# A gated merge's second gate in the second round: two plain column products, or one run of seven block products placed behind the branch products

## The edit

In round 1 the second gate (`C_GF`) becomes a run of seven products. Its weights are loaded behind those of the branches; TensorE does the first gate's two granules, then the two branch granules, then the run. The token sums keep their places in the first four granules of the round, now those of the first gate and the branches, and the last `t_lo` moves to the end of them. From the first branch granule of round 1 on, three granules ahead are split instead of two. The mixing of round 1 comes behind the run's additions, with no split between its two blocks.

```diff
@@ the order of the granules
-        (seven_slot if i >= 2 else column_slot)(w_in, C_GF + 2 * P * i)
+        if i != 1:
+            (seven_slot if i >= 2 else column_slot)(w_in, C_GF + 2 * P * i)
         slot([lambda st, j=j: whole(KD)(st)[:, :, j * P:(j + 1) * P] for j in range(2)],
...
+        if i == 1:
+            seven_slot(w_in, C_GF + 2 * P * i)
@@ which granules are split ahead
-            if g < br_first[2]:
+            if g < runs[0] - 2:
                 return [g + AHEAD]
-            return [a for a in ([g + AHEAD] if g == br_first[2] else []) + [g + AHEAD + 1] if a < G_OUT + AHEAD]
+            return [a for a in ([g + AHEAD] if g == runs[0] - 2 else []) + [g + AHEAD + 1] if a < G_OUT + AHEAD]
@@ ScalarE, round 1
-                        act.wait_ge(used, g + n + 1)
-                        act.wait_ge(mix_step, 3 * 2 * c - (1 if n % 2 else 4))
-                        gate_tanh_of(c, n, GATE_BANKS[n])
+                        if n < 2:
+                            act.wait_ge(used, g + n + 1)
+                            act.wait_ge(mix_step, 3 * 2 * c - (1 if n % 2 else 4))
+                            gate_tanh_of(c, n, GATE_BANKS[n])
                         for m, n_steps in BR_T_HI_AT[n]:
                             take_t_hi(m, n_steps, 0)
-                    g += 4
+                    hi_ahead(g + 4)
+                    keep_first(g + 4)
+                    for n in range(5, 8):
+                        hi_ahead(g + n)
+                    gate_tanh_pair(1, 2)
@@ VectorE
+            def lo_and_sums(g):
+                lo_ahead(g)
+                lo_ahead(g + 1)
+                run_sums(g, 0)
+                run_sums(g, 1)
+                lo_ahead(g + 2)
+                run_sums(g, 2)
+                run_sums(g, 3)
+                run_sums(g, 4)
+                lo_ahead(g + 3)
...
+                elif c == 1:
+                    for n in range(4):
+                        lo_ahead(g + n)
+                        for step in BR_T_STEPS_AT[n]:
+                            token_sums(step, 0)
+                        for m, count in BR_T_LO_AT[n]:
+                            take_t_lo(m, count, 0)
+                    lo_and_sums(g + 4)
...
-                    lo_ahead(g + j)
-                    if c == 1 and j == 0:
-                        take_t_lo(3, 4, 0)
-                    dve.wait_ge(used, g + j + 1)
+                    if c != 1:
+                        lo_ahead(g + j)
+                        dve.wait_ge(used, g + j + 1)
+                    else:
+                        dve.wait_ge(used, g + 8)
@@ TensorE
                 if c == 1:
-                    for n in range(4):
+                    for n in range(2):
                         z_columns(g0 + n, GATE_BANKS[n], (gate_tanh, 4 * c + n + 1))
+                    g0 -= 2
...
+                if c == 1:
+                    in_seven(br_first[c] + 4)
@@ constants
-BR_RUN, BR_RUNS = (6, 4, 5, 7), 4
+BR_RUN, BR_RUNS = (6, 4, 5, 7), 5
-BR_T_LO_AT = ((), (), ((2, 1), (0, 2), (1, 3)), ())
+BR_T_LO_AT = ((), (), ((2, 1), (0, 2), (1, 3)), ((3, 4),))
```

More of the change, by code:

```diff
@@ L778, in gate_tanh_pair @@
             def gate_tanh_pair(c, n):
-                act.wait_ge(up_step, UP_STEPS * (2 * (c - 2) + n // 2 + 1))
+                act.wait_ge(up_step, UP_STEPS * (2 * (c - 2) + n // 2 + 2))
                 for m in range(n, n + 2):
@@ L809, in _ @@
                     b = 2 * c + j
[L810 to L813, removed]
+                    if c != 1:
+                        hi_ahead(g + j)
+                        if c >= 2 and j == 0:
+                            gate_tanh_pair(c, 2)
+                        act.wait_ge(used, g + j + 1)
                     act.wait_ge(mix_step, 3 * b + 3)
@@ L1287, in run_sums @@
                     if g < G_FFN:
-                        dve.wait_ge(gate_tanh, 8 + 2 * i)
+                        dve.wait_ge(gate_tanh, 6 + 2 * i)
                     elif g in ffn_first:
@@ L1352, in _ @@
                 if c >= 2:
[L1353 to L1363, removed]
-                else:
-                    if c == 1:
-                        for n in range(4):
[L1367 to L1371, removed]
+                    lo_and_sums(g)
+                    lo_and_sums(g + 4)
+                    g += 8
+                elif c == 1:
[5 more added lines that the diff above has]
+                            take_t_lo(m, count, 0)
+                    lo_and_sums(g + 4)
+                else:
                     g += 4
```

## The computation

```python
z = h @ w_in[l] + b_in[l]
# gm, gf: the last two blocks of D_MODEL columns of z
mix = jax.nn.sigmoid(gm) * (y_m @ w_br_mlstm[l]) + jax.nn.sigmoid(gf) * (y_f @ w_br_fox[l])
x = x + mix @ w_out[l]
```

## Where the time went without the edit

| what | value |
|---|---|
| time, median of 3 | 761.53 us (761.28 to 761.6) |
| profiled execution: time, span | 761.63 us, 759.9 us |
| busy: TensorE, VectorE, ScalarE | 98%, 70%, 41% of the span |
| mean granted clock of TensorE | 0.997 |
| first gate matmul of round 1 | starts at 264.13 us |
| first branch matmul of round 2 | starts at 320.06 us |
| VectorE, one split of a whole granule | 1.22 us |
| VectorE, four weight sums of a run | 306.54 to 309.15 us |
| VectorE, five additions of a run's products | 0.42 + 0.41 and, after a split, 0.68 + 1.02 us |

### One profiled run, no edit

How to read it: one execution, slowest core, us unless ns; L and a number is a source line. 1 busy time by engine, 2 the same in 40 slices (tenths; PEclk the granted TensorE clock), 3 DMA queues, 4 the chain that set the end, 5 groups by cost and what they waited for, 6 DMA issues and landing times.

```text
span 759.9 us, 11767 instructions
## 1 busy us (share of the span) xinstructions
PE 747.3 (98%) x4755; PEld 655.7 (86%) x4755; DVE 529.3 (70%) x806; ACT 312.4 (41%) x492; POOL 24.1 (3%) x51
## 2 busy tenths in 40 slices
PE   8999999999999999999999999999999999999996
PEld 7988888888676788899888999999999998888885
DVE  5878734347988587986356799999999998533123
ACT  5553213344555343443335344444444445433111
POOL 4000000011200000000000000000000000000000
PEclk9999999999999999999999999999999999999999
DMA  8533323301111031516511313333332334321302
GB/s 244 146 111 111 111 67 127 111 1 56 57 57 57 15 97 56 166 57 212 201 59 56 111 56 112 111 113 111 105 86 93 106 112 166 111 100 66 111 0 111
DMA packets 61802, 75.25 MB, mean 99 GB/s; under 512 B 3682, under 2 KB 49842, under 8 KB 61748
## 3 DMA queue, kind: packets, MB, share of 16 engines
q1 hardware_dynamic: 61744, 74.50, 30.5%
q10 hardware_dynamic: 4, 0.00, 0.0%
HBM read 72.40 MB, written 2.10 MB: 98 GB/s over the span
## 4 chain that ended last, share of the span: by engine, by line
PE 69%; DVE 2%; issue 1%; ACT 1%; POOLq 0%; POOL 0%; ACTq 0%; DVEq 0%
PE bank L1546 22%; PE bank L1548 21%; PE bank L1547 21%; PE bank L1809 1%; PE bank L1771 1%; PE bank L1792 1%; DVE w_lo L943 1%; ACT w_hi L584 0%; DVE t_lo L1323 0%; PE bank L1778 0%; PE bank L1559 0%; DVE t_sum L1319 0%; PE bank L1775 0%; DVE mix_sum L1393 0%; DVE mix_sum L1388 0%
## 5 line engine op out<-in xcount | busy, mean ns | idle before, releaser
L943 DVE TENSOR_TENSOR w_lo<-stage,w_hi 128x1024 fp32r<-128x1024 f32 (+1 forms) x125 | 139.1, 1122 | 114.3 <-ACT w_hi L584 105.3
L1546 PE MATMUL bank<-hT_hi,w_hi 128*128 128x256 f32 (+1 forms) x588 | 193.9, 330 | 0.7 <-issue 0.4
L1548 PE MATMUL bank<-hT_hi,w_lo 128*128 128x256 f32 (+1 forms) x588 | 191.2, 325 | 0.0
L1547 PE MATMUL bank<-hT_lo,w_hi 128*128 128x256 f32 (+1 forms) x588 | 191.1, 325 | 0.0
L584 ACT ACTIVATE w_hi<-stage 128x1024 fp32r<-128x1024 f32 x126 | 122.9, 977 | 143.1 <-PE bank L1548 134.5
L1546 PEld LDWEIGHTS bank<-hT_hi,w_hi 128*128 128x128 f32 x588 | 111.9, 190 | 9.9 <-issue 1.1
L1548 PEld LDWEIGHTS bank<-hT_hi,w_lo 128*128 128x128 f32 x588 | 111.8, 190 | 9.3
L1547 PEld LDWEIGHTS bank<-hT_lo,w_hi 128*128 128x128 f32 x588 | 111.9, 190 | 8.2
L1546 PE MATMUL bank<-t_hi,w_hi 128*128 128x256 f32 x368 | 104.4, 284 | 2.0 <-DVE w_lo L943 2.0
L1547 PE MATMUL bank<-t_lo,w_hi 128*128 128x256 f32 x368 | 104.1, 283 | 0.0
L1548 PE MATMUL bank<-t_hi,w_lo 128*128 128x256 f32 x368 | 104.1, 283 | 0.0
(11 more groups left out here) (218 smaller groups left out, 1052.4 us busy)
## 6 DMA issues: line engine op xcount, KB each, us to landing
stage<-in_w_in SPq DMA_DIRECT2D x21, 1024.0 KB, 5.2
stage<-in_w_gate SPq DMA_DIRECT2D x11, 1024.0 KB, 5.3
stage<-in_w_up SPq DMA_DIRECT2D x11, 1024.0 KB, 5.3
stage<-in_w_down SPq DMA_DIRECT2D x22, 512.0 KB, 4.5
stage<-in_w_out SPq DMA_DIRECT2D x4, 1024.0 KB, 8.9
x_nat<-in_x SPq DMA_DIRECT2D x4, 512.0 KB, 5.7
stage<-in_w_br_mlstm SPq DMA_DIRECT2D x4, 512.0 KB, 3.4
stage<-in_w_br_fox SPq DMA_DIRECT2D x4, 512.0 KB, 4.5
```

What stands on the lines that cost most here:

```text
L943: dve.tensor_tensor(ring_part(w_lo, g), staged(g), ring_part(w_hi, g).bitcast(F32), ALU.subtract).then_inc(lo_split, 1)
L1546: pe.matmul(o, a_hi, b_hi, start=first, stop=False)
L1547: pe.matmul(o, a_hi, b_lo, start=False, stop=False)
L1548: return pe.matmul(o, a_lo, b_hi, start=False, stop=last)
```

## On the chip

The edit cost 0.74% of the run time.

The changed kernel takes 767.42 us (median of 6 runs, 766.3 to 767.84) against 761.57 us (761.28 to 761.94) for the kernel before, measured beside it: a ratio of 1.0074, 95% interval 1.0063 to 1.0085, or 5.85 us more. The profiled execution took 767.55 us, with a span of 765.8 us against 759.9 us.

A forecast was written before the change was run, and what follows sets the result against it. TensorE was taken to bound the stretch, with VectorE paying: 8.3 us of idling against 3.1, less 0.8 saved, counted 4.4 us slower, taken as 3.9. Predicted 765.4 us, range 762.8 to 767.4.

The forecast's parts named there:

- Matmul time saved: Round 1's second gate: 48 long matmuls (10.9 us) become 84 short ones (10.1 us), taking 0.8 us from TensorE's stream.
- Pauses: Between round 1's gate and round 2's branches, TensorE idles 8.3 us against 3.1: 1 us, 4.9 us, then 0.4 and about 2.
- The discount: On the whole count: VectorE may get there a little sooner, so 3.9 us slower was taken instead of 4.4.
- Later rounds neither lose nor give back: Rounds after the changed stretch keep their order, so no further time is lost or regained there.
- the rival view: Experiments' theory C, on VectorE: the new run's 7 us cannot be borne in any order; no chance given.
- The way to the other side: VectorE's idle pieces absorb the added work, mixing starts at 296 us, done before the fourth split is needed; about 759.5 us.

## Afterwards

### Why the prediction was right in direction, and where its terms missed

**The main cause.** One more run of seven products gives VectorE 6.6 us more work, and its order of work puts that, and round 1's mixing in one piece, ahead of what TensorE waits for. TensorE's pauses between round 1's first gate product and round 2's first branch product grew from 2.88 to 8.23 us. Those 5.35 us and 1.5 us of matmuls at half clock, less 0.8 us of saved matmul time, make 6.1 us; the stretch grew by 5.99, the kernel by 5.85. The order is most of the cost: with the first two additions of products put ahead of the next split and weight sums in two runs of products, nothing else, the kernel took 764.2 us instead of 767.4. With the same swap in four runs of products and the mixing taken apart and spread it took 762.6 us, 1.0 us above the kernel before, with all the work done. With most of the mixing left out instead it took 764.5 us: VectorE's last mixing step ended 2.92 us earlier, and TensorE's last pause in this stretch ended 2.92 us earlier too.

**Matmul time saved: right.** The forecast was 0.8 us, from long matmuls 0.227 us apart and short ones 0.12 us apart. Those distances are unchanged wherever the clock is full, and with them the stretch's sum closes within about 0.1 us (6.1 us counted, 5.99 measured).

**Pauses: the sum right, the parts not.** The forecast was 8.3 us of pauses in place of 3.1, and the trace has 8.23 in place of 2.88. It said 1.0 us at round 2's start, 4.9 us before the fourth granule's product and 2.4 us behind it. It was 2.05, 2.80 and 3.38. The forecast let a run's first product start while its second bank was still taken. In the program TensorE waits for both banks ahead of the first product, so it stands still from the start. It also put the split behind the mixing at an end of 310.5 us; it ended at 309.36, because the mixing began at 302.05 instead of 302.8 and two blocks took 6.7 us instead of 7. And it made VectorE's way from that split to the next freed bank too short. From the end of the split to TensorE's release the forecast has about 3.8 us (1.4 us for the fourth granule's product, then the 2.4 us of pause), the trace 5.0: a wait of 0.44 us for ScalarE's copy, one split, four weight sums and two additions.

Two of these errors cancel by structure. The 1.05 us more at round 2's start let TensorE reach the next wait that much later, and a wait that VectorE ends is shorter by as much. The other two cancel by luck: the split came 1.1 us sooner and the way behind it was 1.1 us longer, so the release at 314.33 us stood where the forecast put it. That all these pauses hang on one chain a single move shows: the fourth split put ahead of the mixing removed the middle pause and left the time at 767.9 us, with TensorE let go at 314.08 instead of 314.33 us.

**The clock: missing from the sum.** The forecast had no term for it. TensorE stood idle for 2.65 us up to 309.41, worked 1.4 us and was idle again for 3.09 us. From about 310.8 us its granted clock was at 0.50, the 1.2 GHz level, until about 317.7, and then at 1.00, the 2.4 GHz level, again. Work in that stretch cost 1.5 us more. The Trainium skill, TensorE: Matmul & The Clock Gate, "What's actually happening", says that the gate's ratio is binary, half or full. With that the trace agrees: whole stretches stand at 0.50 or 1.00, and values between are of stretches that span a change. Four variants of the changed kernel still paused between 292 and 330 us, for 1.89 to 4.30 us at the longest, and all show a fall there too; the kernel before paused for 1.72 us and shows none. In the kernel with the work spread, whose longest pause there was 0.59 us, the clock stayed at 1.00 throughout 292 to 330 us. That falls stand beside long pauses is what these traces show, though not beside every one; that the pause is what lowers the clock no run tests by itself.

**The discount: wrong way.** The count gave 4.4 us, and the forecast took 3.9 because VectorE might be sooner. It was sooner by about 1 us at the fourth split, but TensorE waited already from the start of round 2, and the pauses came to the counted sum all the same. The missed clock (1.5 us) and this discount (0.5 us) make up the 2.0 us between 765.4 and 767.42, which lies at the very end of the stated range (762.8 to 767.4).

**Later rounds neither lose nor give back: right for the change, and a hint at the load.** Neither kernel pauses in the rest of rounds 2 and 3. But once the pauses of the 300s were removed by order, pauses of 0.84 and 1.63 us came out in round 3, with VectorE busy almost without a break (6.93 of 7 us). So the rival view, that the load itself is too much, may hold for the last 1.0 us, and for no more. Whether some order removes that too was not tried.

**The way to the other side** (VectorE's idle pieces take up the new work and the mixing ends before it is needed) did not come about: the mixing could only begin at 302.05 us, behind five additions and two more splits, and ended at 308.76.

### What to carry to other kernels

When a bound engine is served by a busy one (VectorE was busy for 70% of the span here, but for 5.93 of the 6 us from 311), cost a change on the server's program order, not on the two engines' sums: list what the server does between two releases and add it up to each wait. Put the short step that frees a bank ahead of long preparation for later, and cut a block of work that nobody waits for into pieces between the releases. The matmuls saved are worth 0.8 us here, while each of the two mixing blocks that stood ahead of the awaited split takes VectorE 3.4 us (6.7 us for both).

If removing a pause leaves the end of the next one where it was, the chain lies on the other engine; look at where the waiting engine resumes, not at the pause's length.

### What the runs showed of the hardware

Around pauses of 1.89 to 4.30 us, each well under 1% of the kernel, TensorE's clock fell to half: in some traces while TensorE still stood idle, in others up to about 1.9 us after it had resumed. In the kernel with only the fourth split moved it was at half twice: for about 3.3 us from 298.3 us on, after one pause of 1.89 us, and in this window, where TensorE was busy for 3.92 of 6 us (the columns are stretch, length, busy time of PE, PEld, DVE, ACT and POOL, granted clock, DMA share, GB/s):

```profile
312.00:318.00 6.00, 3.92 (x18) 3.95 (x19) 5.97 (x11) 3.83 (x5) 0.00 (x0) 0.50 0.00 0
```

With the changed kernel itself the same pause of 1.89 us, up to 297.90 us, left the clock full. So such a pause was followed by a fall in one execution and not in another. This may be why the runs of the changed kernel lie 1.5 us apart (766.3 to 767.84) and those of the kernel before 0.7 us. The mean granted clock of each run points that way: 0.997 in the two runs at 766.3 us, 0.994 or 0.995 in the four from 767.29 to 767.84. Where in the kernel the clock fell only the profiled run shows, so it stays open.

At half clock matmuls of 256 columns start 0.21 us apart. The Trainium skill, TensorE: Matmul & The Clock Gate, "Wait — 56ns, not 53.3ns?", gives the columns divided by 1.2 GHz there, an estimate of 0.213 us, and the trace agrees. At full clock its rule of columns over 2.4 GHz plus about 2.5 ns comes to an estimate of 0.109 us, and for 512 columns it gives 0.216; the trace has 0.12 and 0.227 us for this kernel's three-matmul products, and the measurement decides. So at half clock the matmuls of 256 columns take about 1.8 times as long, not twice.
